# 18 gate/up pairs of the last feed-forward network: seven block products in place of eight

**Profiler page.** One profiled execution on the slowest core, in us unless ns is written; L12 is line 12 of the kernel. 1 busy time (PEld: TensorE's weight loads), 2 busy tenths in 40 slices (PEclk: granted clock), 3 DMA queues, 4 the chain that ended last, 5 costly groups with the idle time before them and its releaser, 6 DMA issues.

```text
span 1979.4 us, 23447 instructions
## 1 busy us (share of the span) xinstructions
PE 1951.1 (99%) x9060; PEld 1620.7 (82%) x9060; DVE 1142.1 (58%) x1720; ACT 720.1 (36%) x1068; POOL 212.1 (11%) x245
## 2 busy tenths in 40 slices
PE   6999999999999999999999999999999999999998
PEld 5888888888888888888888888878888888888887
DVE  7665564799857655645864453586554573333335
ACT  5222222464743213224422221356565452223134
POOL 3110000017701100100110000001101000000000
PEclk9999999999999999999999999999999999999999
DMA  8665552322126655622564443233322233222322
GB/s 336 227 215 172 197 191 96 106 89 86 33 64 223 204 185 183 235 81 89 172 200 138 165 155 116 91 101 113 96 86 86 62 103 106 103 88 94 97 80 69
DMA packets 76350, 263.97 MB, mean 133 GB/s; under 512 B 8897, under 2 KB 11073, under 8 KB 76274
## 3 DMA queue, kind: packets, MB, share of 16 engines
q1 hardware_dynamic: 55296, 190.34, 29.0%
q0 software_dynamic: 20256, 72.02, 11.1%
q10 hardware_dynamic: 722, 0.61, 0.1%
HBM read 260.66 MB, written 2.13 MB: 133 GB/s over the span
## 4 chain that ended last, share of the span: by engine, by line
PE 94%; DVE 3%; POOL 1%; issue 1%; DMA 0%; ACT 0%; SPq 0%; DVEq 0%; ACTq 0%; POOLq 0%
PE bank L1495 30%; PE bank L1500 29%; PE bank L1496 29%; PE bank L1943 1%; DVE dve_tmp L1068 1%; PE bank L1960 1%; PE bank L1875 1%; PE bank L1719 1%; DVE h_lo L1059 1%; PE bank L1721 1%; PE bank L1720 1%; PE bank L1932 0%; PE bank L1850 0%; DVE wlo L871 0%; POOL rstd L389 0%
## 5 line engine op out<-in xcount | busy, mean ns | idle before, releaser
L1495 PE MATMUL bank<-h_hi,whi 128*128 128x512 f32 x1808 | 711.3, 393 | 5.4 <-ACT h_hi L553 2.8
L1496 PE MATMUL bank<-h_hi,wlo 128*128 128x512 f32 x1808 | 705.1, 390 | 0.0
L1500 PE MATMUL bank<-h_lo,whi 128*128 128x512 f32 x1808 | 593.6, 390 | 2.4 <-POOL h_lo L405 2.4
L507 ACT ACTIVATE whi<-wraw 128x1024 fp32r<-128x1024 f32 x338 | 347.0, 1053 | 267.4 <-PE bank L1500 263.9
L871 DVE TENSOR_TENSOR wlo<-wraw,whi 128x1024 fp32r<-128x1024 f32 x324 | 388.9, 1223 | 60.1 <-ACT whi L507 59.8
L1495 PEld LDWEIGHTS bank<-h_hi,whi 128*128 128x128 f32 x1808 | 340.5, 188 | 78.9 <-issue 7.3
L1500 PEld LDWEIGHTS bank<-h_lo,whi 128*128 128x128 f32 x1808 | 339.7, 188 | 75.1 <-POOL h_lo L405 2.9
L1496 PEld LDWEIGHTS bank<-h_hi,wlo 128*128 128x128 f32 x1808 | 340.6, 188 | 68.7
L1495 PE MATMUL bank<-hid_hi,whi 128*128 128x512 f32 (+1 forms) x856 | 328.7, 384 | 0.0
L1500 PE MATMUL bank<-hid_lo,whi 128*128 128x512 f32 (+1 forms) x856 | 328.0, 383 | 0.0
L1496 PE MATMUL bank<-hid_hi,wlo 128*128 128x512 f32 (+1 forms) x856 | 327.9, 383 | 0.0
(11 more groups left out here) (256 smaller groups left out, 1359.5 us busy)
## 6 DMA issues: line engine op xcount, KB each, us to landing
wraw<-in_w_units_dram SPq DMA_DIRECT2D x306, 512.0 KB, 3.5
arena<-in_mod_t_dram POOLq DMA_DIRECT2D x96, 512.0 KB, 5.0
mod_tile<-in_mod_t_dram POOLq DMA_DIRECT2D x32, 512.0 KB, 4.9
wraw<-in_w_units_dram SPq DMA_DIRECT2D x32, 384.0 KB, 3.5
arena<-in_mod_t_dram SPq DMA_DIRECT2D x12, 512.0 KB, 9.6
arena<-in_w_units_dram SPq DMA_DIRECT2D x10, 512.0 KB, 4.5
xT<-in_xt_dram SPq DMA_DIRECT2D x8, 256.0 KB, 4.3
sq<-k_roots POOLq DMA_DIRECT2D x8, 256.0 KB, 3.6
```

Of the source, the lines that this page charges most:

```text
L507: act.activation(whi[:, s % RING, :, :], wraw[:, s % RING, :, :], ACT.Copy).then_inc(hi_ready, 1)
L1495: pe.matmul(dst, whi[:, w, k, :], hi_, start=first, stop=False)
L1496: pe.matmul(dst, wlo[:, w, k, :], hi_, start=False, stop=False)
L1500: return pe.matmul(dst, whi[:, s % RING, k, :], lo_, start=False, stop=last)
```

**Old kernel.**

| quantity | value |
|---|---|
| time, median of 3 runs | 1981.63 us (1981.16 to 1982.28) |
| profiled execution | span 1979.4 us |
| PE busy | 1951.1 us, 99% of the span |
| share of the chain that ended last | PE 94%, DVE 3% |
| VectorE (DVE), ScalarE (ACT), GpSimd (POOL) busy | 1142.1 us, 720.1 us, 212.1 us |
| DVE, 128x256 float32 with a PSUM source (L954) | mean 415 ns |
| ACT, 128x256 copy with a scale (L620), square (L619) | mean 495 ns, 418 ns |
| ACT, weight unit 128x1024 rounded (L507) | mean 1053 ns |
| POOL, weight unit 128x1024 subtracted (L419) | mean 2433 ns |
| POOL, 128x512 subtracted (L405) | mean 1291 ns |
| granted TensorE clock, 1540 to 1940 us | 1.00 |
| the same, 0 to 20, 20 to 40, 40 to 60 us (PE busy 8.13, 17.34, 18.60 us) | 1.00, 0.91, 1.00 |

**Reference program.**

```python
def swiglu(h, w_gu, w_down):
    g, u = jnp.split(h @ w_gu, 2, axis=-1)
    return (jax.nn.silu(g) * u) @ w_down

for i in range(DEPTH):                       # DEPTH = 2
    ...
    h = modulate(rms_norm(x), sh1, sc1)
    x = x + 0.5 * g1[:, None, :] * swiglu(h, ffn1_w_gu[i], ffn1_w_down[i])
    ...
    x = x + g2[:, None, :] * y
    h = modulate(rms_norm(x), sh3, sc3)
    x = x + 0.5 * g3[:, None, :] * swiglu(h, ffn2_w_gu[i], ffn2_w_down[i])
    x = rms_norm(x, post_gain[i])
```

**Change tried.** For each of 18 pairs (the last 4 of the first third, and all of the two later thirds), the 1024 features are halved, the 512 tokens are halved, and the gate unit and the up unit are the two column halves. The eight products of a feature half with a token half and a column half become seven, by the Winograd form of Strassen's scheme: four sums of weight halves for each pair (GpSimd, `wcomb`), four sums of token and feature quarters of `h` once (GpSimd, then split by ScalarE and VectorE), and seven products of 4 feature blocks by 256 tokens. The results gather in three half banks `x`, `y`, `z`, from which ScalarE and VectorE keep or add partial results while the same banks go on accumulating. Each of the seven left factors (128x512) is split into hi and lo on its own. The pair loops of this FFN are unrolled. The first 4 pairs and all down units stay as they were. The sums of `h` are split into `mix`, which takes the place of the attention's buffers, and into one quarter of `h_hi` and `h_lo`.

```diff
+SUM_FFN = (3,)
+PLAIN_PAIRS = 4
+SUM_PAIRS = [third_units(f, t)[0] + 2 * n for f in SUM_FFN for t in range(3)
+             for n in range(0 if t else PLAIN_PAIRS, THIRDS[t][1])]
+PRODUCTS = 7
+
+
+def job(s):
+
+    return s + (PRODUCTS - 2) * sum(a < s for a in SUM_PAIRS)
+
+
+def summed(s):
+
+    return s in SUM_PAIRS or s - 1 in SUM_PAIRS
+
+
+def part_of(s, p):
+
+    return (third_start(s) + p // 2) % RING, 4 * (p % 2)
+
+
...
+def split_free(s):
+
+    if not summed(s - RING):
+        return job(s - RING) + 1
+    last = max(a for a in SUM_PAIRS if a < s)
+    return job(last) + min(2 * (s - last - 2) + 2, PRODUCTS)
+
+
+def part_free(s, p):
+
+    if s - 2 in SUM_PAIRS:
+        return job(s - 2) + p + 1
+    return job(s - RING + p // 2) + 1
+
...
+        mix = sb("mix", [P, 4 * SEQ + 2 * KEYS + 4 * NB * P], F32R)
+        t_hi, t_lo = ([mixed(D * (3 * n + m), D).rearrange("p (k n) -> p k n", k=4) for m in range(3)] for n in range(2))
...
+        hsum = piece(0, KT * SEQ).rearrange("p (k n) -> p k n", k=KT)
+        wcomb = piece(KT * SEQ, 4 * SEQ).rearrange("p (w k n) -> p w k n", w=4, k=4)
+        x_keep = (sq[:, 0, 0:HALF], piece(KT * SEQ + 4 * SEQ, HALF))
+        u2, u3, z_keep = sq[:, 0, HALF:SEQ], sq[:, 1, 0:HALF], sq[:, 1, HALF:SEQ]
+        ups = ssum[:, :]
+        first, second = slice(0, HALF), slice(HALF, SEQ)
+        low_k, high_k = slice(0, 4), slice(4, KT)
+        T_SUMS = ((hsum[:, low_k, first], t_hi[0], t_lo[0]), (hsum[:, low_k, second], t_hi[2], t_lo[2]),
+                  (hsum[:, high_k, second], t_hi[1], t_lo[1]),
+                  (hsum[:, high_k, first], h_hi[:, low_k, second], h_lo[:, low_k, second]))
+        MOVING = ((h_hi[:, low_k, first], h_lo[:, low_k, first]), (t_hi[1], t_lo[1]), (t_hi[0], t_lo[0]),
+                  (h_hi[:, high_k, first], h_lo[:, high_k, first]), (t_hi[2], t_lo[2]),
+                  (h_hi[:, high_k, second], h_lo[:, high_k, second]),
+                  (h_hi[:, low_k, second], h_lo[:, low_k, second]))
+        MOVING_SUM = (0, 3, 1, 0, 2, 0, 4)
+
+        def sum_banks(s):
+
+            return bank[s % 4][:, first], bank[(s + 1) % 4][:, first], bank[4 + s % 4 // 2][:, first]
+        def weight_part(s, p):
+
+            if p in (0, 3):
+                return wraw[:, s % RING, 4 * (p // 3):4 * (p // 3) + 4, :]
+            if p == 6:
+                return wraw[:, (s + 1) % RING, high_k, :]
+            return wcomb[:, (0, 1, 0, 0, 2, 3)[p], :, :]
+
...
+            def sum_h():
+
+                for k in range(KT):
+                    pool.wait_ge(h_ready, KT * 5 + k + 1)
+                    pool.tensor_tensor(hsum[:, k, :], h_hi[:, k, :].bitcast(F32), h_lo[:, k, :].bitcast(F32), ALU.add)\
+                        .then_inc(h_summed, 1)
+
...
+            def combine_h(n):
+
+                h11, h12 = hsum[:, low_k, first], hsum[:, low_k, second]
+                h21, h22 = hsum[:, high_k, first], hsum[:, high_k, second]
+                dst, a, b = ((h11, h12, h11), (h12, h22, h12), (h22, h22, h11), (h21, h21, h22))[n]
+                pool.tensor_tensor(dst, a, b, ALU.subtract).then_inc(t_summed, 1)
+
+            def combine_w(s, w):
+
+                n = SUM_PAIRS.index(s)
+                if n:
+                    pool.wait_ge(lo_ready, job(SUM_PAIRS[n - 1]) + (3, 2, 5, 6)[w])
+                g, u = s % RING, (s + 1) % RING
+                a11, a12, a21, a22 = wraw[:, g, low_k, :], wraw[:, g, high_k, :], wraw[:, u, low_k, :], wraw[:, u, high_k, :]
+                if w == 0:
+                    pool.wait_ge(raw_in[g], 16 * (s // RING + 1))
+                    pool.wait_ge(raw_in[u], 16 * ((s + 1) // RING + 1))
+                    pool.tensor_tensor(wcomb[:, 0, :, :], a21, a22, ALU.add).then_inc(w_combined, 1)
+                elif w == 1:
+                    pool.wait_ge(w_combined, 4 * n + 1)
+                    pool.tensor_tensor(wcomb[:, 1, :, :], wcomb[:, 0, :, :], a11, ALU.subtract).then_inc(w_combined, 1)
+                elif w == 2:
+                    pool.tensor_tensor(wcomb[:, 2, :, :], a11, a21, ALU.subtract).then_inc(w_combined, 1)
+                else:
+                    pool.wait_ge(w_combined, 4 * n + 2)
+                    pool.tensor_tensor(wcomb[:, 3, :, :], a12, wcomb[:, 1, :, :], ALU.subtract).then_inc(w_combined, 1)
+
+            sum_h()
+            s0 = SUM_PAIRS[0]
+            pool.wait_ge(h_summed, KT)
+            combine_h(0)
+            combine_w(s0, 0)
+            combine_h(1)
+            pool.wait_ge(t_summed, 2)
+            combine_h(2)
+            combine_w(s0, 1)
+            pool.wait_ge(t_summed, 3)
+            combine_h(3)
+            combine_w(s0, 2)
+            combine_w(s0, 3)
+            for s in SUM_PAIRS[1:]:
+                for w in range(4):
+                    combine_w(s, w)
 
...
+            def part_hi(s, p):
+
+                n = SUM_PAIRS.index(s)
+                if p in (0, 3):
+                    act.wait_ge(raw_in[s % RING], 16 * (s // RING + 1))
+                elif p == 6:
+                    act.wait_ge(raw_in[(s + 1) % RING], 16 * ((s + 1) // RING + 1))
+                else:
+                    act.wait_ge(w_combined, 4 * n + (0, 2, 1, 0, 3, 4)[p])
+                act.wait_ge(unit_done, part_free(s, p))
+                act.activation(split_part(whi, s, p), weight_part(s, p), ACT.Copy).then_inc(hi_ready, 1)
+
+            def next_hi(s, p):
+
+                if s + 2 in SUM_PAIRS:
+                    part_hi(s + 2, p)
+                elif p in (1, 3, 5, 6):
+                    hi(s + 2 + (1, 3, 5, 6).index(p))
+
+            def round_t(m):
+
+                if m == 3:
+                    act.wait_ge(unit_done, job(SUM_PAIRS[0]))
+                src, dst, _ = T_SUMS[m]
+                act.wait_ge(t_summed, m + 1)
+                act.activation(dst, src, ACT.Copy).then_inc(t_rounded, 1)
+
+            def sum_pair(s, tile):
+
+                n, j, q = SUM_PAIRS.index(s), job(s), tile % 2
+                x, _, z = sum_banks(s)
+                act.wait_ge(unit_done, j + 1)
+                act.wait_ge(evicted, s - 2)
+                act.activation(x_keep[q], x, ACT.Copy).then_inc(x_kept, 1)
+                next_hi(s, 0)
+                next_hi(s, 1)
+                act.wait_ge(unit_done, j + 3)
+                act.wait_ge(evicted, s)
+                act.activation(z_keep, z, ACT.Copy).then_inc(z_kept, 1)
+                next_hi(s, 2)
+                act.wait_ge(unit_done, j + 4)
+                act.activation(act_tmp[:, q, first], x, ACT.Silu)
+                next_hi(s, 3)
+                next_hi(s, 4)
+                act.wait_ge(c12_ready, n + 1)
+                act.activation(act_tmp[:, q, second], act_tmp[:, q, second], ACT.Silu).then_inc(act_out, 1)
+                next_hi(s, 5)
+                next_hi(s, 6)
+                act.wait_ge(evicted, s + 2)
+                act.activation(hid_hi[:, tile, :], dve_tmp[:, q, :], ACT.Copy).then_inc(hid_rounded, 1)
 
...
+                            if s + 4 in SUM_PAIRS:
+                                into = s + 4 if s + 2 not in SUM_PAIRS else s + 2
+                                for p in range(4) if into == s + 4 else range(4, PRODUCTS):
+                                    part_hi(into, p)
+                            else:
+                                hi(s + 4, i)
+                                hi(s + 5, i)
                             if not gate_first:
                                 act.wait_ge(evicted, s + 2 + 4 * i)
                                 act.activation(hid_hi[:, bass.ds(i * 2 + h0 + q, 1), :], dve_tmp[:, q:q + 1, :],
                                                ACT.Copy).then_inc(hid_rounded, 1)
+                    if f in SUM_FFN:
+                        if t == 0:
+                            up_body(up, 0, 0, True)
+                            up_body(up + 4, 0, 2)
+                            for m in range(4):
+                                round_t(m)
+                        for tile in range(0 if t else PLAIN_PAIRS, k):
+                            sum_pair(up + 2 * tile, tile)
+                        if t < 2:
+                            for q in range(4):
+                                hi(down + q + 4)
+                            for p in range(PRODUCTS):
+                                part_hi(down + KT, p)
+                        else:
+                            down_stats(down, st)
+                        continue
...
+            def next_lo(s, p):
+
+                if s + 2 in SUM_PAIRS:
+                    part_lo(s + 2, p)
+                elif p in (1, 3, 5, 6):
+                    lo(s + 2 + (1, 3, 5, 6).index(p))
+
+            def split_t(m):
+
+                src, hi_, dst = T_SUMS[m]
+                dve.wait_ge(t_rounded, m + 1)
+                dve.tensor_tensor(dst, src, hi_.bitcast(F32), ALU.subtract).then_inc(t_split, 1)
+
+            def sum_pair(s, tile, outs, rounded):
+
```

(160 more changed lines are left out.)

2 lines of the change are left out of this document (removed).

**After the run.** Run time went up by 1.0%.

The change takes 2001.76 us (2001.16 to 2002.23) against 1981.52 us (four runs; 1981.63 over the three counted earlier): 20.2 us slower, ratio 1.0101 (95% interval 1.0086 to 1.0115). The profiled execution has a span of 1999.4 us.

The account below looks back on a forecast made before the run. The prediction took TensorE to bound the last feed-forward network: -14.5 us from the pairs, +6.4 for a stall, +1.1 at the last down units and +1 for the clock make -6, so 1975.7 us, range 1969 to 1986.

Parts of the forecast that it names:

- A summed pair takes 84 matmuls of 0.120 us, 10.08 us, and 18 pairs give 14.5 us: Last feed-forward network: a summed pair takes 10.08 us against a plain pair's 10.89, 0.81 less; 18 pairs save 14.5 us.
- I expect TensorE to keep its pace: Summed pairs: the loop of ScalarE and VectorE takes 9.2 to 10 us, so TensorE keeps its 10.08, little to spare.
- VectorE's 7.7 us: Each summed pair: VectorE's seven splits, product, hidden split and five adds take about 7.7 us of 10.08.
- A stall of 6.4 us in the first summed pair: Second product waits for the third sum of h, rounded and split behind the last plain pair's work: 6.4 us, once.
- 1 us for the clock: Behind the stall in the first summed pair: a clock that falls may cost about 1 us.
- 1.1 us at the last down units: End of the last third: the hidden tile comes later against down units of only 6 blocks, costing 1.1 us.
- The other side: ScalarE and VectorE's loop takes 11.1 us a pair, costing 18 us more, about 1993; any slower outcome had chance 0.17.

**Why the prediction was wrong.**

The forecast was 1975.7 us, 6 us faster; the kernel takes 2001.8, 20 us slower. **Main cause: the sums that the change gives to GpSimd stop VectorE.** In these traces a VectorE operation whose two tensor operands both lie in SBUF gets nowhere while a GpSimd operation on SBUF runs: the product of silu and up took 1.45 us instead of 0.69. With GpSimd's sums cut to a few columns and every wait, split and matmul kept, the kernel took 1977.1 us. So 24.6 us (2001.8 less 1977.1) of the 26.1 between forecast and result are this. What costs is the stopping of VectorE and not GpSimd's own time: from 1605 to 1953 us the chain of work that ended last holds no piece of GpSimd.

The Trainium skill, page "SBUF — State Buffer", states it: by its section "Who interferes with whom" a DVE instruction with two SBUF inputs contends with a GpSimd instruction that reads SBUF, and one with at most one SBUF input, outside certain faster modes, does not; by its section "SBUF: two separate sides" whichever of the two starts first holds the shared ports for its whole instruction and the other fully blocks. The trace agrees: the product ended 0.55 us behind the GpSimd operation that was running when it started. It agrees for one SBUF operand too: with up moved into PSUM the same product took 0.69 us inside a running GpSimd operation.

Point by point:

- **A summed pair takes 84 matmuls of 0.120 us, 10.08 us, and 18 pairs give 14.5 us.** The price is right: with the weight sums cut to 8 columns a pair took 10.07 us. The step that failed is the next one, "I expect TensorE to keep its pace". VectorE's 7.7 us were added up from durations measured with an idle GpSimd, in a pair in which GpSimd now works four times for 1.29 us. Three VectorE operations are stretched, the product by 0.76 us, one split of a weight part by 1.09 and one add by 0.62. All three stand on the loop of VectorE and ScalarE from one pair's product to the next, and a middle pair takes 11.5 us. The 17 pairs behind the first took 188.4 us instead of 171.4: 17.0 us of the miss. Before the change 17 pairs take 185.0, so the saving became a loss of 3.4.
- **The sums of h have no term.** Their effect on VectorE was put at nothing without a reason. They run while VectorE norms `h` and splits weights for the first pairs; its 0.75 us operations took up to 1.89, and the four plain pairs 5.8 us more. With only these sums cut to 8 columns the kernel took 1996.8 us and the plain pairs 45.5 us as before.
- **A stall of 6.4 us in the first summed pair, and 1 us for the clock.** The mechanism was right, and so was the size of the stall without GpSimd's sums: 6.2 us between two matmuls, but with about 2 us for the clock. With the sums it was 8.4 and 2.4, and the pair took 20.7 us where the forecast gives 17.5: 3.2 us of the miss. With the weight sums alone cut the pair took 17.9 us, with the sums of `h` alone cut 20.7, so the added length comes from the weight sums. That the order of work made the stall was shown: with all sums small and the first three sums of `h` rounded and split one pair earlier, the first pair took 10.6 us and the kernel 1969.4.
- **1.1 us at the last down units.** Measured 1.2.
- **The other side.** It was named: 11.1 us a pair through semaphore hops or contention of GpSimd with VectorE, 1993 us. The mechanism was the second of these, and the 17 pairs behind the first took 11.08 us each on average (188.4 / 17), a few of them 10.1 and the middle ones 11.5. That this meets the 11.1 is luck, for the forecast worked it out from no duration of GpSimd or VectorE. What this rival left out is the same contention in the plain pairs and in the first summed pair, and it had been given too small a chance: 0.17 for any slower outcome. Semaphore hops alone are ruled out, for they were all kept in the run with 10.07 us a pair.

The three misses, 17.0, 5.8 and 3.2 us, make 26.0 of the 26.1. With GpSimd's sums cut to 8 columns the 17 pairs took 172.3 us, the plain pairs 45.5 and the first summed pair 18.1, so 16.1, 5.8 and 2.6 us of the three are GpSimd's sums. About 1.5 us are not: 0.6 us in the first pair, and 0.9 us of the 17, which lie in the last pair of each third. In that run such a pair took 10.45 us, and its last product waited for an add that VectorE made only behind the split of a down unit (read off the trace, not tested).

What stays open: no run did the four weight sums without GpSimd. With two of VectorE's stretched operations freed by PSUM operands the whole computation took 1993.3 us, with the earlier rounding alone 1998.2, both still slower than before; the two were not tried together. The first of them had been expected at 1985 to 1992 us; that another split had moved under a GpSimd operation and made the 1.3 us above it was read off the trace and not tested.

**What to carry to other kernels.**

An idle GpSimd was not free capacity here, in a kernel in which VectorE works with two SBUF operands: count GpSimd's time as VectorE's wherever the two overlap, or give VectorE's operations a PSUM operand, as the product was given one (1.45 us became 0.69). Before adding up an engine's durations, ask what else ran when they were measured. And where a new buffer must be ready at a first use, look not only at when its source is ready but at what stands ahead of it in the streams of the engines that prepare it.

**What the runs showed of the hardware.**

- The exclusion works in both directions. In the start of the changed kernel a GpSimd add that began 0.15 us into a VectorE split took 2.19 us instead of 1.29, in the timelines of DVE and of POOL:

```profile
1622.78 1.21 DVE L1085 TENSOR_TENSOR wlo<-wraw,whi 128x1024 fp32r<-128x1024 f32 x1
```

```profile
1622.93 2.19 POOL L581 TENSOR_TENSOR arena<-h_hi,h_lo 128x512 f32<-128x512 f32 x1 [1.29 <-DVE h_lo L1322]
```

  Where both queue without a pause, from 1651 to 1657 us, GpSimd's 128x512 operations took 1.73 to 1.75 us instead of 1.29, and VectorE's of that size 1.77 to 1.78 instead of 0.69 (one took 2.89 at 1644.54, beside a 128x1024 operation of GpSimd): each waits for the other in turn, and neither runs at its price.
- The record's starts do not settle who was first to within 0.05 us: the VectorE operation at 1615.14 us waited for a GpSimd operation recorded at 1615.19.
- A short silence of TensorE was dear. Behind 8 us without a matmul the granted clock read 0.50, and the matmuls of 256 tokens started 0.21 us apart instead of 0.12 until the clock was back at 1.00; behind 3.7 us between two matmuls, with the rounding done earlier, a stretch of 5 us read 0.71. Of its two levels, 2.4 and 1.2 GHz, 0.50 is the lower, 1.2 GHz.
- ScalarE's operations kept their durations throughout (0.61 to 0.64 us for rounding 128x512), beside either engine.
